# Moving small steps between engines and units in a three-layer fp32 block kernel: k's copy, squares, row of scales, gates, powers of the delta rule

## The diff under test

In layers 0 and 1, the last of the four copies of turned q and k (the second half of k, at TURN_QK_AT[3], unit 59) goes from ScalarE to VectorE, and at unit 56 ScalarE takes the squares of the convolution's branch ahead of its copy of q. In `norm_in`, VectorE makes the low parts 6 and 7 before the update of piece 6 of x, not after. In layer 2 the cumulative sum of the decay moves from unit 23 to 24; the DMA issues of the LRU's matrices go from ahead of ScalarE's first splits to between those of units 5 and 6; the transposed power of the delta rule is no longer a second squaring but a transpose of the new P, made in the product's unit, with the turn of v one unit earlier; and the row of scales of the last feed-forward part is made after unit 5, not 6.

```diff
-GCUM_AT, DECAY_AT, ... = 23, 25, 26, 27, 28
+GCUM_AT, DECAY_AT, ... = 24, 25, 26, 27, 28
-V_TURN_AT, GATED_AT, WU_AT = 53, (53, 55, 54), 57
+V_TURN_AT, GATED_AT, WU_AT = 52, (53, 55, 54), 57
...
 # mixers_act
+            if u == MEAN_AT + 1:
+                act.wait_ge(s_lna, 3 * l + 1)
+                act.wait_ge(s_ssb, 8 * l + 2)
+                act.activation(sq, acc, ACT.Square).then_inc(s_sqr, 1)
-            if u in TURN_QK_AT:
+            if u in TURN_QK_AT[:3]:
...
-            if u == MEAN_AT + 1:
-                act.wait_ge(s_lna, 3 * l + 1)
-                act.wait_ge(s_ssb, 8 * l + 2)
-                act.activation(sq, acc, ACT.Square).then_inc(s_sqr, 1)
...
 # mixers2_act
-            if u in POWER_AT[:4]:
-                r = POWER_AT.index(u)
+            if u in PRODUCT_AT[:4]:
+                r = PRODUCT_AT.index(u)
...
-                act.wait_ge(s_sq, 2 * r + 2)
+                act.wait_ge(s_Pt, r + 2)
                 act.activation(PmT, pair(6), ACT.Copy).then_inc(s_pte, 1)
...
 # ScalarE, layer 2
-            act.wait_ge(s_bd, 2)
-            for w, bd in (("lru_wa", wa_bd), ("lru_wx", wx_bd)):
-                m = a2(w).rearrange("(n b) i j -> b i n j", b=2)
-                for b in range(2):
-                    act.dma_start(bd[64 * b:64 * b + 64, :, 64 * b:64 * b + 64], m[b]).then_inc(s_w2, 16)
...
+                    if (c, i) in ((0, 5), (0, 6)):
+                        act.wait_ge(s_bd, 2)
+                        w, bd = (("lru_wa", wa_bd), ("lru_wx", wx_bd))[i - 5]
+                        m = a2(w).rearrange("(n b) i j -> b i n j", b=2)
+                        for b in range(2):
+                            act.dma_start(bd[64 * b:64 * b + 64, :, 64 * b:64 * b + 64], m[b]).then_inc(s_w2, 16)
...
 # mixers_dve
+            if u == TURN_QK_AT[3]:
+                dve.wait_ge(s_qkt, 4 * l + 4)
+                for b in range(2):
+                    rows = slice(64 * b, 64 * b + 64)
+                    ins = dve.tensor_copy(k_apart[1][rows, :, b * S:(b + 1) * S], quad(TURN_QK_BANK[3])[rows, :, :])
+                ins.then_inc(s_qk, 1)
...
 # mixers2_dve, POWER_AT
-                dve.wait_ge(s_sq, min(2 * r + 2, 9))
+                dve.wait_ge(s_sq, r + 1)
                 dve.tensor_copy(Pm, pair(2)).then_inc(s_P, 1)
...
 # VectorE, norm_in
-                low(n, g, 4, 6)
+                low(n, g, 4, 8)
                 update(6)
-                low(n, g, 6, 8)
...
 # mixers2_pe
-                pe.wait_ge(s_pte if k else s_l2n, 5 if k else 2)
+                pe.wait_ge(s_pte if k else s_l2n, 4 if k else 2)
...
                 each(2, lambda m: PmT[:, m, :], lambda m: Pm[:, m, :], s_sq)
-                if r < 4:
-                    each(6, lambda m: Pm[:, m, :], lambda m: PmT[:, m, :], s_sq)
             if u in PRODUCT_AT:
                 r = PRODUCT_AT.index(u)
                 pe.wait_ge(s_P, r + 2)
+                if r == 3:
+                    pe.wait_ge(s_kvb, 2)
+                if r < 4:
+                    for m in range(8):
+                        last = pe.transpose(pair(6)[:, m, :], Pm[:, m, :], ident)
+                    last.then_inc(s_Pt, 1)
...
 # TensorE, last feed-forward part
-                if i == 6:
+                if i == 5:
                     row_of_scales(n)
```

More of the change, by code:

```diff
@@ L117 @@
 LRU_CONV_AT, LRU_MIX_AT, LRU_A_AT, LRU_SCAN_AT, LRU_SQ_AT, LRU_RMS_AT = 8, 13, 15, 17, 19, 22
-GCUM_AT, DECAY_AT, DECAY_T_AT, DECAY_EXP_AT, DECAY_MASK_AT = 23, 25, 26, 27, 28
+GCUM_AT, DECAY_AT, DECAY_T_AT, DECAY_EXP_AT, DECAY_MASK_AT = 24, 25, 26, 27, 28
 CONV_AT, SILU_AT, L2_AT, L2_ROW_AT = (29, 34, 46), (33, 38, 50), (35, 40), (36, 41)
```

## The program it belongs to

```python
# layers 0 and 1: the projection, then the branches beside it
proj = rmsnorm(x, g_pre_mix[l]) @ w_in[l]
y_a = conformer_conv(...)      # ends in a layer norm over channels, silu, then rms_normalize
y_b = dilated_attention(...)   # rope, scores q k^T, softmax, times v
...
# layer 2, inside chunk_gated_delta_rule: T is the inverse of I + M by powers of N = -M
N = -M
T = jnp.eye(C) + N
P = N
for _ in range(GDN_CHUNK_LOG2 - 1):          # five rounds
    P = P @ P
    T = T + T @ P
# and the decay of the rule
gcum = jnp.cumsum(gc, axis=-1)
# the LRU's block matrices
r = jax.nn.sigmoid(einsum('bshi,hij->bshj', xblk, wa) + ba)
i = jax.nn.sigmoid(einsum('bshi,hij->bshj', xblk, wx) + bx)
```

## Where the time went without the edit

| what | value |
|---|---|
| time, median of 3 runs | 3342.1 us (3335.06 to 3342.2) |
| the profiled execution's own time | 3339.59 us |
| its span | 3337.8 us |
| TensorE (PE) busy | 3303.6 us, 99% |
| weight loads of TensorE (PEld) busy | 2817.4 us, 84% |
| VectorE (DVE) busy | 2013.3 us, 60% |
| ScalarE (ACT) busy | 1652.8 us, 50% |
| granted TensorE clock | 0.999 |
| chain that ended last | PE 96%, DVE 2%, ACT 1%, issue 1% |

### One profiled run, no edit

How to read it: one execution, slowest core, us unless ns; L and a number is a source line. 1 busy time by engine, 2 the same in 40 slices (tenths; PEclk the granted TensorE clock), 3 DMA queues, 4 the chain that set the end, 5 groups by cost and what they waited for, 6 DMA issues and landing times.

```text
span 3337.8 us, 45835 instructions
## 1 busy us (share of the span) xinstructions
PE 3303.6 (99%) x17103; PEld 2817.4 (84%) x17103; DVE 2013.3 (60%) x2487; ACT 1652.8 (50%) x2043; POOL 0.2 (0%) x4
## 2 busy tenths in 40 slices
PE   8999999999999999999999999999999999999999
PEld 8888888888888988888888888899898888888887
DVE  6876655455444796664444444577565777777544
ACT  5565544444343556454444434464544656556443
POOL 0000000000000000000000000000000000000000
PEclk9999999999999999999999999999999999999999
DMA  7645666666666654566666666555346565565654
GB/s 233 177 127 170 178 189 188 189 189 189 206 193 193 184 176 126 174 179 189 189 189 188 189 204 197 183 165 152 113 146 208 164 193 178 182 195 178 213 193 164
DMA packets 268764, 603.60 MB, mean 181 GB/s; under 512 B 22136, under 2 KB 24669, under 8 KB 268637
## 3 DMA queue, kind: packets, MB, share of 16 engines
q1 hardware_dynamic: 263661, 592.39, 58.8%
q10 hardware_dynamic: 4976, 9.44, 0.9%
HBM read 599.66 MB, written 2.10 MB: 180 GB/s over the span
## 4 chain that ended last, share of the span: by engine, by line
PE 96%; DVE 2%; ACT 1%; issue 1%; DMA 0%; SPq 0%; ACTq 0%; DVEq 0%
PE PS L1940 94%; PE PS L1742 1%; DVE x L1466 0%; PE PS L2065 0%; PE PS L1721 0%; DVE WL L1379 0%; ACT WH L785 0%; DMA WS<-in_w_in_dram 0%; DVE XT L1399 0%; ACT XT L806 0%; DVE SCR L1446 0%; PE PS L1689 0%; ACT XL L875 0%; PE PS L1732 0%; DVE XL L995 0%
## 5 line engine op out<-in xcount | busy, mean ns | idle before, releaser
L1379 DVE TENSOR_TENSOR WL<-WS,WH 128x1024 fp32r<-128x1024 f32 x1120 | 1363.1, 1223 | 1129.4 <-ACT WH L785 1128.3
L785 ACT ACTIVATE WH<-WS 128x1024 fp32r<-128x1024 f32 x1120 | 1176.3, 1059 | 1454.1 <-PE PS L1940 1390.2
L1940 PE MATMUL PS<-WH,XT 128*128 128x512 f32 x4544 | 1400.8, 392 | 0.3 <-ACT XT L806 0.3
L1940 PEld LDWEIGHTS PS<-WH,XT 128*128 128x128 f32 x4544 | 852.7, 188 | 176.7 <-issue 1.2
L1940 PE MATMUL PS<-WL,XT 128*128 128x512 f32 x2272 | 855.2, 389 | 0.0
L1940 PE MATMUL PS<-XT,WH 128*128 128x256 f32 (+1 forms) x3208 | 834.9, 335 | 3.9 <-DVE WL L1379 3.2
L1940 PE MATMUL PS<-XT,WL 128*128 128x256 f32 x2304 | 649.2, 282 | 0.0
L1940 PEld LDWEIGHTS PS<-XT,WH 128*128 128x128 f32 x3208 | 549.2, 190 | 72.9 <-issue 6.0
L1940 PE MATMUL PS<-WH,HT 128*128 128x512 f32 x2112 | 568.4, 389 | 0.0
L1940 PEld LDWEIGHTS PS<-WL,XT 128*128 128x128 f32 x2272 | 426.9, 188 | 86.1
L1940 PEld LDWEIGHTS PS<-WH,HT 128*128 128x128 f32 x2112 | 396.0, 188 | 82.2 <-DVE WL L1379 0.2
(11 more groups left out here) (269 smaller groups left out, 1129.9 us busy)
## 6 DMA issues: line engine op xcount, KB each, us to landing
WS<-in_w_in_dram SPq DMA_DIRECT2D x232, 512.0 KB, 3.7
WS<-in_w_gate_dram SPq DMA_DIRECT2D x176, 512.0 KB, 3.6
WS<-in_w_up_dram SPq DMA_DIRECT2D x176, 512.0 KB, 3.6
WS<-in_w_down_dram SPq DMA_DIRECT2D x176, 512.0 KB, 3.7
WS<-in_ffn_up_dram SPq DMA_DIRECT2D x176, 512.0 KB, 4.4
WS<-in_w_out_dram SPq DMA_DIRECT2D x96, 512.0 KB, 4.2
WS<-in_ffn_down_dram SPq DMA_DIRECT2D x88, 512.0 KB, 3.9
x<-in_x_dram SPq DMA_DIRECT2D x4, 512.0 KB, 5.1
```

The costliest lines, as they stand in the source:

```text
L785: act.activation(WH[:, i % RING, :], WS[:, i % RING, :], ACT.Copy).then_inc(s_hi, 1)
L1379: dve.tensor_tensor(WL[:, i % RING, :], WS[:, i % RING, :], WH[:, i % RING, :].bitcast(F32), ALU.subtract).then_inc(s_lo, 1)
L1940: return pe.matmul(o, w, r, start=start, stop=stop, skip_group_check=True)
```

## On the chip

Faster: a run takes 0.53% less time than it did.

| what | before | after |
|---|---|---|
| time, median of 6 runs each | 3342.15 us (3335.06 to 3344.21) | 3322.03 us (3318.05 to 3327.16) |
| ratio | 1 | 0.9947, 95% interval 0.9935 to 0.9959 |
| the profiled execution's own time | 3339.59 us | 3318.05 us |
| its span | 3337.8 us | 3316.1 us |
| TensorE busy | 3303.6 us | 3290.6 us |

The medians differ by 20.1 us; the ratio is worth 0.0053 x 3342 = 17.7 us, between 13.7 and 21.7. The times of one kernel lie in two groups some 8 us apart: of the six before, one at 3335.06 us and five from 3341.42 us up; of the six after, three from 3318.05 to 3318.36 us and three from 3325.70 to 3327.16 us. So the median after, 3322.03 us, lies between the groups, at a time that no execution took.

A forecast was written before the change was run, and what follows sets the result against it. TensorE was taken to bound the kernel, so only its waits could be won: 4 (exponential) + 1.2 (column sums) + 1.9 (decay) + 2.2 (low weights) + 1.2 (low parts) = 10.5 us, likeliest 3332 us, within 3325 and 3340.

The forecast's parts named there:

- The bound: Whole kernel: TensorE, busy 3303.6 of 3337.8 us, bounds it; the change can win only from the 34 us it waits.
- The powers: Delta rule in layer 2: 32 matmuls at 0.12 us become 32 transposes at 0.13 us, so nothing changes.
- The copy behind the transposes: Delta rule: the copy of the transposed power has one unit of main products to finish in, which hides it.
- the feared wait of about 3 us a round: Delta rule, slower case: TensorE waits for transpose and copy in each of four rounds, 12 us in all; slower 0.04.
- The exponential: Attention, layers 0 and 1: moving k's copy off ScalarE shortens the 5.8 us wait by about 2 us a layer, 4 together.
- The short waits: Smaller TensorE waits: column sums 1.2 us, decay's sum 1.9, low weights 2.2, low parts 1.2 to be gained.
- The column sums: Layers 0 and 1: squares ahead of q's copy should end the 1.2 us of waits, two of 0.6 us.
- the decay: Layer 2: the decay's sum one unit later should end the 1.9 us wait for the LRU's root.
- The low parts: norm_in: low parts before the update end 2.0 us of waits, but the update comes later, so 1.2 us gained.
- The row of scales and the moved DMA issues: Last feed-forward part and layer 2: earlier row and later DMA issues gain 2.2 of 3.2 us of low-weight waits.

## Looking back

### Why the kernel became faster by more than forecast

The forecast was 10.5 us, 3332 us within 3325 to 3340; the medians came to 3342.15 and 3322.03 us, ratio 0.9947 (0.9935 to 0.9959). The main cause is removed work and removed waits of TensorE, 15.4 us found place by place in the two traces, and each part came back when it was put back, alone or with two other small parts. The forecast named all the waits, but took the one removal of TensorE's work, worth 3.56 us, for nothing. All 15.4 us together do not yet leave the range: 3342.1 - 15.4 = 3326.7 us lies inside it. The rest of the surplus, which brought the median below 3325 us, is a difference between executions that no part of the change is shown to make (the last paragraph).

**The bound: right in the engine, too narrow in the way to win.** That TensorE sets the end was right. That the change could win only from TensorE's waits was not: its idle time fell by 8.7 us (34.2 to 25.5), but its busy time fell by 13.0 us (3303.6 to 3290.6), part of it the removed work and part the faster rate at the end. ScalarE and VectorE gained or lost 5 us each, and no wait of TensorE that is left grew by more than the 0.5 us at the start of the program.

**The powers: the step that failed.** The forecast said that 32 matmuls at 0.12 us become 32 transposes at 0.13 us, an even trade. It had divided the busy time of a group by its records and taken a record for a matmul. A float32 matmul of 128x128 is two records here: the group fell from 192 to 128 records when 32 matmuls went. A squaring of eight matmuls costs 1.87 us (sixteen of them 3.73 us, 0.233 us each) and eight transposes 0.87 us, so each of four rounds saves about 0.9 us; the stretch became 3.56 us shorter, and grew by 3.52 us when the second squaring was put back alone. The Trainium skill says on the page FP8 and Floating Point Precision (Matmul Precision, TensorE Precision Notes) that a true FP32 product makes four passes through the array. The measured 0.233 us agrees with that: four passes of 128 columns are 512 columns, and a 128x512 product of the weight units, one record, takes 0.23 us from start to start in the trace of before; as an estimate, the four passes would take as long. The mistake could have been seen ahead of the run: the source issues 96 such products into that group, and the profile listed 192.

**The copy behind the transposes.** That ScalarE's copy of the transposed power would hide under one unit was right: it ended 2.0 us or more before TensorE wanted it, so the feared wait of about 3 us a round did not come.

**The exponential: right mechanism, too large.** Taking k's copies (2.04 us) from ScalarE was to save 2 us a layer. TensorE's longest wait there fell from 2.8 to 1.5 us, and the two layers gave 2.63 us where 4 were forecast. What limits it next is VectorE, which now makes three low weights in a row ahead of the reciprocal, where it made two before (timeline of after, start us, us):

```profile
207.79 2.45 DVE L1013 COPY SCR<-PS 64x1024 f32<-64x1024 f32 x2
...
211.37 2.94 ACT L785 ACTIVATE WH<-WS 128x1024 fp32r<-128x1024 f32 x3
...
212.44 3.50 DVE L1386 TENSOR_TENSOR WL<-WS,WH 128x1024 fp32r<-128x1024 f32 x3 [1.01 <-ACT WH L785]
...
214.21 0.45 ACT L447 ACTIVATE XL<-PS,SM 128x256 f32<-128x256 f32 x1
...
215.86 1.75 DVE L996 RECIPROCAL XL<-XL 128x256 f32<-128x256 f32 x1
```

The copy of k takes VectorE 2.45 us, almost all of it in a gap of 2.12 us that it had before as well. ScalarE's root, which the reciprocal reads, is done at 214.66 us; the reciprocal starts 1.2 us later, behind the low weights of the three splits that ScalarE does in a row from 211.37 us.

**The short waits: right in kind, off in size.** The column sums gave 1.75 us where the waits were 1.2, the decay 2.13 where the wait was 1.9. Part of the surplus is the slower restart of TensorE behind a wait: two matmuls of the column sums took 0.70 us after a wait of 0.61 us, and 0.60 us elsewhere in the same trace without one. The low parts gave 2.5 us, not 1.2: the forecast feared that the later update of x would become the next wait, but four transposes run before TensorE needs it, and the waits for updates of x are 3.9 us in either order. The row of scales and the moved DMA issues gave 1.29 and 0.55 us, 1.8 where 2.2 was forecast: of the 3.2 us of waits for low weights only 1.4 and 0.3 us lay at these two places, and the other 1.5 us at the start of the program, which the change does not touch. One gain had no term in the forecast: in the trace of before the clock fell to half behind the exponential's wait of layer 0, which cost 1.03 us. It did not at the equal wait of layer 1, so whether an execution pays this is luck.

**What no step foresaw.** In the up projection of the last feed-forward part TensorE went 9.06 us faster in the profile after, all but 0.24 us of it without a wait less: 2.77 instead of 2.83 us a unit, at the full clock in both. No single part of the change is shown to make it. With the row of scales alone put back the profiled execution kept 2.77 us, with each of the other parts put back it took 2.83 us, and the kernel before ran at both rates in one execution. In five of the six profiled executions one rate held through the stage: the two at 2.77 us took 3318.05 and 3319.71 us, in the lower of the two groups of times of their kernels, and the three at 2.83 us took 3329.86, 3332.77 and 3333.18 us, with the upper times. Of the measured difference, 2.3 us by the ratio and 4.7 us by the medians lie beyond the 15.4 us. Three of six times after and one of six before lie in a lower group, and group against group the kernels differ by 15.6 and 16.8 us; so most of what lies beyond is luck in how many executions fell into which group. That the rate makes the groups is inferred, and what chooses between the two rates stays open.

### What to carry to other kernels

Before a group's busy time is divided by its count, count the instructions that the source issues into it: a record need not be one matmul, and a float32 product costs twice a transpose of the same size. Where one engine is busy for 99% of the span, list its waits one by one, and take each for its row and a little more, except where the engine behind it has a queue of its own that becomes the next limit. When a profile shows a gain in a stage that the change does not touch, match the records of the two traces one by one before a cause is put on it. When the times of one kernel lie in two groups, compare group with group, as a median between them is a time that no execution took.

### What the runs showed of the hardware

TensorE ran one and the same stream of matmuls at two steady rates. In the up projection, a 128x512 and a 128x256 product together take 0.347 or 0.353 us from start to start; in the trace of before the rate changed behind a short wait (2.77 us a unit from 2617.92 to 2626.24 us, then a weight load waited 0.29 us, then 2.83 us a unit to the end of the stage, 480 us on). The granted clock was 1.00 in both. Which of the two a wait leaves behind, no run here shows.

After a wait TensorE's clock sometimes falls from 2.4 to 1.2 GHz, and sometimes not, after the same wait. In before it did in layer 0, where a wait of 2.78 us stood ahead of it (windows of that trace: stretch; its us; busy us of PE, PEld, DVE, ACT, POOL; granted clock; DMA share; GB/s; the wait ends at 220.94 us):

```profile
215.00:222.40 7.40, 4.62 (x27) 3.73 (x27) 6.35 (x7) 5.20 (x11) 0.00 (x0) 1.00 0.53 149
222.40:225.80 3.40, 3.40 (x19) 3.40 (x18) 1.98 (x3) 2.16 (x7) 0.00 (x0) 0.51 0.83 242
225.80:230.00 4.20, 4.20 (x34) 4.05 (x34) 2.51 (x3) 2.75 (x6) 0.00 (x0) 0.99 0.13 45
```

It cost 1.03 us there; the equal wait of layer 1 cost nothing more. With the attention's part put back it was layer 1 that fell and layer 0 that did not.
